# A layer's first two FFN panels: half of their products in plain fp32, whole pieces, pieces loaded sooner

### Which function is being tuned?

```python
c_act = jax.nn.silu(c)
mods = (c_act @ w_ada[l] + b_ada[l]).astype(h.dtype)
(sh1, sc1, gt1, sh2, sc2, gt2, sh3, sc3, gt3) = jnp.split(mods, 3 * N_SUBLAYERS, axis=-1)
u = modulate(h, sh1, sc1)          # h * (1 + sc1) + sh1
f = swiglu(u, ffn1_w1[l], ffn1_w3[l], ffn1_w2[l])   # (silu(u @ w1) * (u @ w3)) @ w2
h = layer_norm(DEEPNORM_ALPHA * h + FFN_RESIDUAL_WEIGHT * (1.0 + gt1[:, None, :]) * f,
               ln1_g[l], ln1_b[l])
...
```

### What was edited?

- Order of the first loads: panels 0 and 1 come ahead of pieces 2 and 3; piece 3 comes in one transfer instead of four. Later, pieces 4, 5, 10 and 11 each move up one place.
- For chunks 0 to 3 (WHOLE = 4) of panels 0 and 1, TensorE multiplies tmp with the raw panel, both fp32, in one instruction for each chunk and tile. These chunks are no longer split by ScalarE and VectorE (two of the four parts of each panel are left). The fp32 inputs of chunks 4 to 7 go into gate.
- Chunks 4 to 7 are multiplied as split products, both panels inside one loop over the chunks, and the four accumulators end together.
- In piece 3 VectorE takes the four table products in the order 0, 2, 1, 3, with a store after each pair (first_store), so that chunk 6 has its coefficients after two of them.
- The fillers are placed anew, first_input stands between the table products, and w2's split of block 0 moves.

```diff
@@ -95,7 +95,7 @@
 LOADS = (
-    "d0 w2 d1 w3 a4 d2 w4 w5 d3 a5 w6 d4 a6 a7 d5 a8 a9 d6 w7 w8 d7 w9 a10 d8 w10 a11 d9 a12 "
+    "d0 w2 d1 a4 w3 d2 w4 a5 w5 d3 w6 d4 a6 a7 d5 a8 a9 d6 w7 w8 d7 a10 w9 d8 a11 w10 d9 a12 "
     "a13 d10 z0 z1 z2 o0 a14 o1 a15 g0 g1 g2 g3 d11 g4 d12 g5 d13 g6 d14 g7 d15 g8 d16 g9 d17 "
     "g10 d18 d19 l0 m0 a16 a17"
 )
@@ -104,7 +104,7 @@
 def stream():
-    order = [("ada", 0), ("ada", 1), ("w", 0), ("ada", 2), ("ada", 3), ("w", 1)]
+    order = [("ada", 0), ("ada", 1), ("w", 0), ("w", 1), ("ada", 2), ("ada", 3)]
     for load in LOADS.split():
         kind, base = KINDS[load[0]]
         order.append((kind, base + int(load[1:])))
@@ -115,7 +115,8 @@
 ORDER = stream()
 STREAM = [what for what in ORDER if what[0] not in ("w2", "second")]
 PLACE = {what: n for n, what in enumerate(STREAM)}
-QUARTERED = (PLACE["ada", EARLY - 1],)
+PAIRS = (0, 2, 1, 3)
+WHOLE = 4
@@ -283,13 +284,17 @@
         def tick(w, q):
-            return 4 * w + q + 1
+            return 4 * w + q + 1 - 2 * min(w + 1, FIRST)
         halves, parts = (slice(0, H), slice(H, D)), (slice(0, H), slice(H, H + 2 * P), slice(H + 2 * P, D))
         last_parts = slice(0, 2 * P), slice(2 * P, H), slice(H, D)
         PARTS = [list(zip(cols, banks)) for cols, banks in ((halves, (0, 1)), (halves, (2, 3)), (parts, (4, 5, 1)), (last_parts, (2, 3, 0)))]
         PARTS_BEFORE = [sum(len(p) for p in PARTS[:l]) for l in range(5)]
+
+        def first_u(k):
+
+            return (tmp if k < WHOLE else gate)[:, k % 4 * 2 * P:(k % 4 + 1) * 2 * P]
         def part_of(cols, bank):
             return ps[:, bank, 0:cols.stop - cols.start]
@@ -384,13 +385,7 @@
                     dst = dst[:, :, 0:width(x)]
                 else:
                     src = t["up"][1, x - G0]
-                if n in QUARTERED:
-                    for q in range(GROUPS):
-                        rows = src.shape[1] // GROUPS
-                        part = slice(q * rows, (q + 1) * rows)
-                        sp.dma_start(dst[:, part], src[:, part]).then_inc(raw_in[SLOT[n]][q], 16)
-                else:
-                    sp.dma_start(dst[:, :, :], src).then_inc(raw_in[SLOT[n]][0], 16)
+                sp.dma_start(dst[:, :, :], src).then_inc(raw_in[SLOT[n]], 16)
             def load_last(j):
@@ -564,14 +559,25 @@
             pe.wait_ge(c_ok, 1)
             stay_busy(TR + 1, 4)
-            for q in range(EARLY):
-                for tile in range(2):
-                    mm = panel_product(bank(tile), 0, tile, 2 * q, 2 * q + 2, U1, per=1, first=tile == PREV)
-                    if q == EARLY - 1:
-                        mm.then_inc(up_done, 1)
-                stay_busy(TR + 1, (0, 4, 2, 0)[q])
+
+            for w in range(FIRST):
+                n = PLACE["w", w]
+                landed(pe, n)
+                for k in range(WHOLE):
+                    pe.wait_ge(u32_ok, k + 1)
+                    if k == 2 or (w, k) == (1, 0):
+                        pe.wait_ge(uh_ok, 2)
+                        stay_busy(0, 2)
+                    for tile in range(2):
+                        pe.matmul(bank(2 * w + tile), first_u(k)[:, tile * P:(tile + 1) * P], raw[SLOT[n]][:, k], start=(k == 0), stop=False)
+            stay_busy(0, 2)
+            for k in range(WHOLE, KC):
+                for w in range(FIRST):
+                    for tile in range(2):
+                        mm = panel_product(bank(2 * w + tile), w, tile, k, k + 1, U1, per=1, first=tile == PREV)
+                        if k == KC - 1:
+                            mm.then_inc(up_done, 1)
             for tile in range(2):
-                panel_product(bank(2 + tile), 1, tile, 0, KC, first=tile == PREV).then_inc(up_done, 1)
                 gated_transposes(tile)
             down(0)
             gated_transposes(2)
@@ -820,24 +826,21 @@
             load_table(ACT.Silu)
             act.wait_ge(c_spread, 1)
             act.activation(c_row[:, :], ps[:, TR:TR + 2].rearrange("p b n -> p (b n)"), ACT.Silu).then_inc(c_ok, 1)
-            for q in range(EARLY):
-                act.wait_ge(mod_ok, 2 * (q + 1))
-                act.wait_ge(x_t, q + 1)
-
-                above(act, u_ready, 2 * q - 2)
-                for k in (2 * q, 2 * q + 1):
-                    src, m = ps[:, q, k % 2 * 2 * P:(k % 2 + 1) * 2 * P], coef[:, 0]
-                    act.activation(tmp[:, k % 4 * 2 * P:(k % 4 + 1) * 2 * P], src, ACT.Identity,
-                                   bias=m[:, 1, k:k + 1], scale=m[:, 0, k:k + 1]).then_inc(u32_ok, 1)
-                    act.activation(u_hi[:, :, k], src.rearrange("p (t n) -> p t n", t=2), ACT.Identity,
-                                   bias=m[:, 1, k:k + 1], scale=m[:, 0, k:k + 1]).then_inc(uh_ok, 1)
-                if q == 1:
-                    high_part(0, 0, 4)
-            high_part(1, 0, 4)
+            for k in range(KC):
+                act.wait_ge(early_ok, k // 2 * 2 + 2 if k < KC - 1 else KC + 2)
+                act.wait_ge(x_t, k // 2 + 1)
+                src, m = ps[:, k // 2, k % 2 * 2 * P:(k % 2 + 1) * 2 * P], coef[:, 0]
+                act.activation(first_u(k), src, ACT.Identity, bias=m[:, 1, k:k + 1], scale=m[:, 0, k:k + 1]).then_inc(u32_ok, 1)
+                act.activation(u_hi[:, :, k], src.rearrange("p (t n) -> p t n", t=2), ACT.Identity,
+                               bias=m[:, 1, k:k + 1], scale=m[:, 0, k:k + 1]).then_inc(uh_ok, 1)
+                if k == WHOLE - 1:
+                    high_part(0, 2, 4)
+                    high_part(1, 2, 4)
+                if k == KC - 2:
+                    for j in range(2):
+                        w2_high(0, j)
             silu(0)
             silu(1)
-            for j in range(2):
-                w2_high(0, j)
             gated_high(0)
             gated_high(1)
             silu(2)
@@ -968,30 +971,32 @@
             def ada(a, g0=0, g1=GROUPS):
                 n = PLACE["ada", a]
-                for g in range(g0, g1):
+                for g in PAIRS[g0:g1] if a == EARLY - 1 else range(g0, g1):
                     if a < EARLY:
                         out = coef[:, 0, g // 2, 2 * a + g % 2:2 * a + g % 2 + 1]
                     else:
                         k = unit_half(a)[0] * KC + GROUPS * unit_half(a)[1] + g
                         out = mods[:, k:k + 1]
-                    landed(dve, n, g)
+                    landed(dve, n)
                     row = piece[SLOT[n]][:, g]
                     dve.scalar_tensor_tensor(row, row, 1.0, c_row[:, :], ALU.mult, ALU.mult, accum_out=out).then_inc(ada_sum, 1)
             def ada_store(a):
                 dve.wait_ge(ada_sum, GROUPS * (a + 1))
-                if a < EARLY:
-                    for x, (unit, plus) in enumerate(((SC1, 1.0), (SH1, 0.0))):
-                        b = V_BADA + unit * KC + 2 * a
-                        y = coef[:, 0, x, 2 * a:2 * a + 2]
-                        dve.scalar_tensor_tensor(y, y, plus, vec[:, b:b + 2], ALU.add, ALU.add).then_inc(mod_ok, 1)
-                    return
                 unit, half = unit_half(a)
                 b = unit * KC + GROUPS * half
                 y = mods[:, b:b + GROUPS]
                 dve.scalar_tensor_tensor(y, y, 1.0 if unit in GATES else 0.0, vec[:, V_BADA + b:V_BADA + b + GROUPS],
                                          ALU.add, ALU.add).then_inc(mod_ok, 2)
+
+            def first_store(k0, k1):
+
+                dve.wait_ge(ada_sum, 2 * k1)
+                for x, (unit, plus) in enumerate(((SC1, 1.0), (SH1, 0.0))):
+                    b = V_BADA + unit * KC
+                    y = coef[:, 0, x, k0:k1]
+                    dve.scalar_tensor_tensor(y, y, plus, vec[:, b + k0:b + k1], ALU.add, ALU.add).then_inc(early_ok, 1)
             def coefs(s):
@@ -1019,7 +1024,7 @@
             def first_input(k):
-                u = tmp[:, k % 4 * 2 * P:(k % 4 + 1) * 2 * P].rearrange("p (t n) -> p t n", t=2)
+                u = first_u(k).rearrange("p (t n) -> p t n", t=2)
                 dve.wait_ge(u32_ok, k + 1)
                 dve.wait_ge(uh_ok, k + 1)
                 dve.tensor_tensor(u_lo[:, :, k], u, u_hi[:, :, k].bitcast(f32), ALU.subtract).then_inc(u_ready, 1)
@@ -1068,28 +1073,31 @@
             dve.wait_ge(c_ok, 1)
             ada(0)
             dve.wait_ge(vec_in, 16)
-            ada_store(0)
+            first_store(0, 2)
             first_input(0)
             first_input(1)
             ada(1)
-            ada_store(1)
-            low_part(dve, 0, 0, 1)
+            first_store(2, 4)
             first_input(2)
             first_input(3)
-            low_part(dve, 0, 1, 4)
+            low_part(dve, 0, 2, 4)
+            low_part(dve, 1, 2, 4)
             ada(2)
-            ada_store(2)
+            first_store(4, 6)
+            first_input(4)
             ada(3, 0, 1)
-            first_input(4)
             first_input(5)
-            ada(3, 1, 4)
-            ada_store(3)
+            ada(3, 1, 2)
```

(25 more changed lines are left out.)

### Where does the old version spend its time?

How to read it: one execution, slowest core, us unless ns; L and a number is a source line. 1 busy time by engine, 2 the same in 40 slices (tenths; PEclk the granted TensorE clock), 3 DMA queues, 4 the chain that set the end, 5 groups by cost and what they waited for, 6 DMA issues and landing times.

```text
span 393.8 us, 4508 instructions; the slowest of 8 cores (389.7 to 393.8 us)
## 1 busy us (share of the span) xinstructions
PE 356.2 (90%) x1652; PEld 283.9 (72%) x1652; DVE 321.5 (82%) x503; ACT 200.6 (51%) x311; POOL 7.5 (2%) x16
## 2 busy tenths in 40 slices
PE   3346999999999999899999999999899999999980
PEld 1315578888888888688888887875587888888860
DVE  0547884794859985978799999989899999989997
ACT  2104374444343634434533655478488777768610
POOL 0000000000000000000000011000000000000011
PEclk9995999999999999999999999999999999999996
DMA  7999999999999999999989999799999999999722
GB/s 211 297 313 355 307 340 340 301 315 286 330 348 330 335 318 321 340 326 301 315 302 297 347 328 327 285 303 328 316 326 338 345 333 348 338 336 344 273 79 80
DMA packets 14727, 121.10 MB, mean 308 GB/s; under 512 B 1457, under 2 KB 2481, under 8 KB 7026
## 3 DMA queue, kind: packets, MB, share of 16 engines
q1 hardware_dynamic: 14018, 118.33, 91.1%
q0 software_dynamic: 688, 2.49, 2.0%
HBM read 120.29 MB, written 0.52 MB: 307 GB/s over the span
## 4 chain that ended last, share of the span: by engine, by line
PE 64%; DVE 20%; DMA 10%; ACT 2%; issue 2%; SPq 1%; POOL 1%; DVEq 0%; ACTq 0%
PE ps L470 13%; PE ps L472 13%; PE ps L471 13%; DVE piece L979 8%; PE ps L511 7%; PE ps L512 7%; PE ps L513 7%; DMA piece<-ada 5%; DMA raw<-up 5%; DVE low L361 5%; PE ps L496 1%; PE ps L646 1%; DVE u_lo L1035 1%; DVE stats L1055 1%; DVE h L1051 1%
## 5 line engine op out<-in xcount | busy, mean ns | idle before, releaser
L470 PE MATMUL ps<-high,u_hi 128*128 128x512 f32 (+1 forms) x296 | 119.4, 403 | 11.2 <-DVE low L361 9.8
L361 DVE TENSOR_TENSOR low<-raw,high 128x1024 fp32r<-128x1024 f32 (+1 forms) x100 | 115.5, 1200 | 12.8 <-ACT high L750 12.3
L472 PE MATMUL ps<-high,u_lo 128*128 128x512 f32 (+1 forms) x296 | 115.7, 391 | 0.0
L471 PE MATMUL ps<-low,u_hi 128*128 128x512 f32 (+1 forms) x296 | 115.5, 390 | 0.0
L750 ACT ACTIVATE high<-raw 128x1024 fp32r<-128x1024 f32 (+1 forms) x100 | 97.7, 1039 | 5.2 <-DMA raw<-up 5.0
L979 DVE SCALAR_TENSOR_TENSOR piece<-piece,c_row 128x1024 f32<-128x1024 f32 x72 | 84.6, 1221 | 16.1 <-DMA piece<-ada 16.1
L470 PEld LDWEIGHTS ps<-high,u_hi 128*128 128x128 f32 x296 | 56.2, 190 | 25.4 <-DVE low L361 11.1
L472 PEld LDWEIGHTS ps<-high,u_lo 128*128 128x128 f32 x296 | 56.1, 190 | 11.8
L471 PEld LDWEIGHTS ps<-low,u_hi 128*128 128x128 f32 x296 | 56.3, 190 | 10.6 <-issue 0.2
L511 PE MATMUL ps<-w_hi,gt_hi 128*128 128x512 f32 (+1 forms) x154 | 56.0, 363 | 0.5 <-DVE gt_lo L966 0.4
L513 PE MATMUL ps<-w_hi,gt_lo 128*128 128x512 f32 (+1 forms) x154 | 55.3, 359 | 0.0
(11 more groups left out here) (124 smaller groups left out, 264.0 us busy)
## 6 DMA issues: line engine op xcount, KB each, us to landing
raw<-up SPq DMA_DIRECT2D x22, 2048.0 KB, 20.0
piece<-ada SPq DMA_DIRECT2D x17, 2048.0 KB, 16.5
w_raw<-down SPq DMA_DIRECT2D x17, 1024.0 KB, 13.6
raw<-w_in SPq DMA_DIRECT2D x2, 2048.0 KB, 17.6
raw<-w_out SPq DMA_DIRECT2D x2, 2048.0 KB, 14.6
third_raw<-down SPq DMA_DIRECT2D x3, 1024.0 KB, 16.0
piece<-ada SPq DMA_DIRECT2D x4, 512.0 KB, 32.3
piece<-down SPq DMA_DIRECT2D x2, 1024.0 KB, 16.6
```

The lines of the kernel that those rows point to most:

```text
L361: eng.tensor_tensor(low[s][:, k, 0:n], raw[s][:, k, 0:n], high[w % HIGH][:, k, 0:n].bitcast(f32), ALU.subtract).then_inc(low_ok, 1)
L470: pe.matmul(out, x_h, high[hs][:, k, 0:n], start=(k == 0), stop=False)
L471: pe.matmul(out, x_h, low[ls][:, k, 0:n], start=False, stop=False)
L472: mm = pe.matmul(out, x_l, high[hs][:, k, 0:n], start=False, stop=(k == last))
```

### How long did it take before?

| what | before |
|---|---|
| time, median of 3 runs | 406.44 us (395.86, 406.44, 415.44) |
| the profiled execution's time | 395.59 us |
| its span, slowest core (all cores) | 393.8 us (389.7 to 393.8) |
| TensorE busy | 356.2 us, 90% |
| VectorE busy | 321.5 us, 82% |
| ScalarE busy | 200.6 us, 51% |
| HBM read | 120.29 MB, 307 GB/s over the span |
| chain that ended last | PE 64%, DVE 20%, DMA 10%, ACT 2%, issue 2% |

### What was predicted before the run?

TensorE was taken to set the time once the front panels are done. From the profiled 395.6 us, a first down product 0 to 2 us earlier, partly lost again later, gave 395 us, no change; range 389 to 405 us.

### What happened to the run time?

Run time went up by 1.5%.

The changed kernel took 401.28 us (median of 4 runs, 400.57 to 402.75). Its ratio to the kernel before is 1.015, with a 95% interval of 1.0126 to 1.0173: slower, by about 6 us. Two of the four runs of before (406.44 and 415.44 us) were disturbed and are left out of the ratio; the other two took 395.86 and 395.26 us.

The account below looks back on a forecast made before the run.

Parts of the forecast that it names:

- one moment: End of the front: the change acts only through the first down product's start, right behind the transposes at 63.89 us.
- lack of spare share: Loads: transfers at a share of 1.00 can hardly bring panels earlier, so part of the gain is lost again later.
- two chains: Front: the last piece's work, ending near 59.3 us, and TensorE's own work, near 63 us, compete to set its end.
- TensorE's own: Front: fp32 products, fillers and split products on TensorE, from panel 0's landing, end near 63 us.
- the last piece's chain: Front: landing at about 50.2 us, then table products 4.6, store and modulation 1.7, 12 products 2.8: ends near 59.3 us.
- panel 0's landing: Start of TensorE's work in the front: the first panel's load was estimated to arrive at 28 us.
- 21.6 us of fp32 products and fillers: Front, TensorE: 16 fp32 products and 8 fillers at 0.9 us each take 21.6 us.
- 3 for the low clock: Front, TensorE: about 3 us more because the granted clock is 0.61.
- 11 of split products: Front, TensorE: 48 split products are left behind the fp32 ones and take 11 us.
- the gated tile: End of the front: splitting of gated tiles, no longer hidden behind panel 1, adds 1 us.
- The slower case that was named: Front: all fp32 products run at the low clock, first down product at 69 us, 401 us; slower by over 2%: chance 0.13.
- the range given: Whole kernel: 389 to 405 us, as times before spread widely; chance of staying within 2% 0.63.

### Why was the prediction wrong?

**The main cause.** The change made the kernel 1.5% slower (ratio 1.015, 1.0126 to 1.0173) mainly because its new load order puts piece 5, 2 MB of w_ada, ahead of panel 5 and so ahead of w2's block 3, the 1 MB of weights of a down product. That order alone, put into the kernel before, gave a ratio of 1.0155 (1.0067 to 1.0243); the changed kernel with this one piece put back gave 1.0032 (0.9987 to 1.0077). (The section on the change says that each of four pieces moves up one place; piece 5 in fact passes two loads, panel 5 and block 3.) At the 320 GB/s that the changed kernel's transfers reach between 75 and 100 us (318, 306, 321, 318 and 336 in five stretches), 2 MB (2.10 million bytes) are 6.6 us. With the new order alone put into the kernel before, block 3 was issued at 86.88 us as before (slowest core), and its rounding started 6.8 us later (101.0 against 94.2 us, means of the eight cores). In the changed kernel it started 6.1 us later than before in the mean (100.2), and 4.6 later than with piece 5 put back (95.7); why that is less than 6.6 is open. In its slowest core it started 7.4 us later (102.14 against 94.76 us). ScalarE, whose order is fixed, waited 10.37 us for it with the next silu behind it, TensorE stood 3.69 us, and the lowered clock took 1.7 us more by estimate.

The Trainium skill, page "DMA: Bandwidth & Descriptors", section "Two DMAs through the same engine are not ordered", says that within one queue of one DMA engine the descriptors start in order, though an earlier one may not have finished writing when a later one completes. The runs fit the first half: with the new order alone, a piece put ahead in the queue held back the block behind it by 6.8 us, about its own length.

**The step that failed.** The prediction said that the change acts through one moment, the start of the first down product, and weighed the load order only as a lack of spare share in which to bring panels earlier. It gave the four moved pieces no price. But the change acts through a second moment, 40 us later: block 3's arrival. How much room it had could be read from before: the gated product that follows block 3's rounding was done at 98.54 us, and TensorE came to it at 100.54, 2.0 us later. The stalls say the same: a rounding at 101.91 us with the front of before made TensorE stand 5.05 us, so one at 96.86 would just have done, 2.1 us behind that of before (94.76). Of the 7.4 us by which the block came later, about 2 fell into that room, 1.5 were covered because TensorE itself came later, and 3.7 became the stall. A share of 1.00 of the transfers was read as "nothing can come sooner"; it also means that what is moved ahead pushes back what stands behind it.

**The front.** The prediction saw two chains and expected TensorE's own to be the longer, ending near 63 us, with the first down product at 62 to 65 us and 0 to 2 us gained. The structure was right: the last piece's chain, put at 59.3 us, has its input ready at 56.71 us, and 12 products of 0.23 us behind it would end at 59.5. But the gain did not follow from the prediction's own sum: panel 0's landing at 28, 21.6 us of fp32 products and fillers, 3 for the low clock and 11 of split products make 63.6, and with 1 us for the gated tile 64.6 us, which is already later than the 64.02 of before. In the slowest core the chain ended at 64.25 and the first down product started at 65.56 us. Over the eight cores it is 64.9 us against 63.6: 1.3 us lost. Panel 0 landed at 29.75 us, not the 28 that was estimated, and this is the term of the front that was most mis-sized. The fp32 products and fillers with the low clock took 23.2 us instead of 24.6, the split products 11.3 instead of 11, the gated tile 1.3 instead of 1. The price of an fp32 product held, at 0.86 us each against 0.9. For the whole front, 16 fp32 products cost 2.9 us more than the split ones that they replace (16 x (0.86 - 0.68)), and the eight fillers some 7 us, of which before had six; with the load order of before, taking six fillers away let the down product start 2.6 us earlier in the mean (62.5 against 65.2).

**Why VectorE's relief bought nothing.** VectorE lost 4 splits of about 1.15 us (busy 321.5 to 317.8 us), all in a stretch in which TensorE's chain was the longer one.

**The slower case that was named** was a first down product at 69 us from a low clock on all fp32 products, 401 us. The time came out at 401 us, but not by that way, so the agreement is luck: after the first four fp32 products, 6.42 us for four, the others ran at full speed. It is luck too that 401.3 us lies inside the range given and less than 2% above before: the range was made wide for the spread of the times, and it held no step that could make the kernel 1.5% slower by its loads.

**Why the two losses do not add.** The front alone would be worth 0.3 to 0.7% (the ratios with piece 5 or all pieces put back) and the load order alone 1.55%; together they are 1.5%. The interval of the load order alone (0.7 to 2.4%) is wide enough to hold part of this. The traces give a reason for the rest: with the changed front TensorE reaches the late block 1.1 us later, the block itself comes 0.7 us earlier, and so TensorE stands less there, 2.4 us in the mean of the cores against 4.3, and its clock falls in three cores instead of seven.

### What carries over to other kernels?

When a queue of loads is full all the time, an order of loads is a list of deadlines: moving a 2 MB load up by two places held back the block behind it by up to its whole length (here 4.6 and 6.8 us, of 6.6), and what counts is the room that each passed load has (here about 2 us). Find that room for each passed load by its first reader's wait and by how long the result then lies ready, also where that reader is not the engine that sets the time, since an in-order engine that waits for a late block also holds back short work that the busiest engine needs. And price work that is moved to a busy engine with what stands beside it: fillers that were free in idle time are no longer free once real work fills the gap.

### What did the runs show of the hardware?

- An fp32 product of 128x512 took 0.86 us at full clock, 1.26 times the three split products of 0.228 us each that do the same.
- TensorE's granted clock fell after one idle time of 3.69 us: the means of the next two stretches of 5 us are 0.73 and 0.93, and after them it is 1.00 again. The Trainium skill, page "TensorE: Matmul & The Clock Gate", section "What's actually happening", describes the gate as one that throttles an idle engine; the stretches agree, with 1.7 us lost here.
- Idle times of like length did not all lower the clock. In the changed kernel it stayed at 1.00 in the five cores that waited 2.71 us or less at this place. With the new load order alone it fell in a core that waited 2.16 us (0.75 and 0.91 in the stretches of 5 us from 100 and 105 us) and stayed at 1.00 in one that waited 2.94 us.
- The page "HBM Reference" of the Trainium skill, section "Specifications (TRN2)", gives about 358 GB/s as the effective rate of one core. In this kernel, stretches of 40 us in FFN1 held 325 and 328 GB/s before (share of the transfers 1.00) and 303 and 313 after (0.91 and 0.94), below that rate; single stretches of 5 us lay above it, at 362 in the slowest core after and at up to 413 in another.
